# Six bias buffers, early state stores and a moved value cache copy in a hybrid decoder layer

### What is the reference?

```python
h = rmsnorm(x, g_pre_mix)
z = h @ w_in                       # rq, rk, rv, rg, aq, ak, av
...
S_new, ro = retention_chunk(ret_state, rq, rk, rv, log_g)
...
bias = bias_k[jnp.minimum(jnp.maximum(dist, 0), nk)].transpose(2, 0, 1)
s = jnp.einsum('bnqhd,bnkhd->bnhqk', qs, kb) + bias
s = jnp.where(valid[None, :, None], s, -jnp.inf)
m = jnp.max(s, axis=-1)
p = jnp.exp(s - m[..., None])
...
k_all = jnp.concatenate([k_buf.astype(ak.dtype), ak], axis=1)
v_all = jnp.concatenate([v_buf.astype(av.dtype), av], axis=1)
k_new, v_new = k_all[:, T:], v_all[:, T:]
...
mix = jnp.concatenate([ro, ao], axis=-1) @ w_out
x = x + rmsnorm(mix, g_post_mix)
h = rmsnorm(x, g_pre_ffn)
gu = h @ w_gu
f = (jax.nn.silu(gate) * up) @ w_down
x = x + rmsnorm(f, g_post_ffn)
```

### What was edited?

There are six bias buffers in place of three; the first three lie where the distance table and its row lay. The biases of heads 0 to 2 are read in the query stage, right behind the store of the table, for which SyncE now waits there, and GpSimd adds their padding ahead of the group norm. The two states are stored, and the decode distance table is loaded, ahead of the loads of bias 3 to 5. `xres` lies over the new buffers and is loaded after the last head's scores. The eight transfers of the value cache copy are issued with down block 6, behind blocks 2 to 5 and ahead of blocks 6 and 7.

```diff
--- before.py
+++ after.py
@@ -299,7 +299,7 @@
 
 
     FREE = W + 4 * SLOT
-    bias = [mem.at(f"bias{i}", [128, NKEY], FREE + i * 4 * NKEY) for i in range(3)]
+    bias = [mem.at(f"bias{i}", [128, NKEY], at + i % 3 * 4 * NKEY) for i, at in enumerate(3 * [ZS] + 3 * [FREE])]
     pad = mem.at("pad", [128, NKEY], TURN_Q)
     LEAD = 128 - SHORT
     S_led = [mem.at("S_sb0", [128, LEAD + NKEY], FREE + 3 * 4 * NKEY), mem.at("S_sb1", [128, LEAD + NKEY], KV + RK_OFF + MATE * 4 * WID)]
@@ -361,7 +361,7 @@
     gn_sum, gn_mean, oc_ready, oc_squared, gn_sqsum, gn_var, gn_rstd, on_ready, og_ready, mixr_ready = map(
         sem, ("gn_sum", "gn_mean", "oc_ready", "oc_squared", "gn_sqsum", "gn_var", "gn_rstd", "on_ready", "og_ready", "mixr_ready"))
     kept, new_rows_stored, kv_stored = sem("kept"), sem("new_rows_stored"), sem("kv_stored")
-    pad_landed, bias_landed, bias_ready = sem("pad_landed"), sems("bias_landed", 3), sem("bias_ready")
+    pad_landed, bias_landed, bias_ready = sem("pad_landed"), sems("bias_landed", len(bias)), sem("bias_ready")
     K_landed, V_landed, ds_landed, Q_set = sem("K_landed"), sem("V_landed"), sem("ds_landed"), sem("Q_set")
     rel_t_set, rel3_landed, rel_t_ready = sem("rel_t_set"), sem("rel3_landed"), sem("rel_t_ready")
     rel_t_hi_ready, rel_t_lo_ready, ds_ready = map(sem, ("rel_t_hi_ready", "rel_t_lo_ready", "ds_ready"))
@@ -578,7 +578,6 @@
                     sp.dma_start(x_dec[:, :, :], A["x_dec"]).then_inc(x_landed[t % 3], 16)
 
 
-            COPY_AFTER = (unit_of(RQ, 0), unit_of(AV, 1))
             copies = []
             COPY_ROWS = (L - DEC_T) // 8
             for new, old in (("ks_sample", "cache_k"), ("vs_sample", "cache_v")):
@@ -617,16 +616,22 @@
             def rest_of(cache):
                 return A[cache][REST:L, :].rearrange("(g x) c -> g (x c)", x=16)[:, WIDE * WID:].rearrange("g (x c) -> g x c", x=4)
 
-            tab_on_its_way = False
+            def load_bias(h):
+                if h >= len(bias):
+                    sp.wait_ge(E_ready, h - len(bias) + 1)
+                for at, n, cols in ((EVEN_W, OTHER_KEYS, slice(0, OTHER_KEYS)), (0, SEQ // 2, slice(OTHER_KEYS, NKEY))):
+                    sp.dma_start(bias[h % len(bias)][:, cols], bass.AP(tensor=tab.tensor, offset=h * TABW + at, ap=[[1, 128], [1, n]])).then_inc(bias_landed[h % len(bias)], 16)
+
             for n in range(RING_W, UNITS):
                 load_piece(n)
-                if n in COPY_AFTER:
+                if n == unit_of(RQ, 0):
                     for _ in range(8):
                         copy_window()
-                    if not tab_on_its_way:
-                        sp.wait_ge(row_ready, 3)
-                        sp.dma_start(tab, row[:, :]).then_inc(tab_stored, 16)
-                        tab_on_its_way = True
+                    sp.wait_ge(row_ready, 3)
+                    sp.dma_start(tab, row[:, :]).then_inc(tab_stored, 16)
+                    sp.wait_ge(tab_stored, 16)
+                    for h in range(3):
+                        load_bias(h)
                 if n == unit_of(AK, 3):
                     sp.wait_ge(own_out, 1)
                     sp.dma_start(pad[:, :], A["c_pad"]).then_inc(pad_landed, 16)
@@ -640,34 +645,23 @@
                         sp.dma_start(rel3[i * ROWS:i * ROWS + ROWS, :], A["rel_rows"]).then_inc(rel3_landed, 16)
                     sp.dma_start(whose[:, :], A["c_whose"]).then_inc(rel3_landed, 16)
 
-            def load_bias(h):
-                if h >= 3:
-                    sp.wait_ge(E_ready, h - 2)
-                for at, n, cols in ((EVEN_W, OTHER_KEYS, slice(0, OTHER_KEYS)), (0, SEQ // 2, slice(OTHER_KEYS, NKEY))):
-                    sp.dma_start(bias[h % 3][:, cols], bass.AP(tensor=tab.tensor, offset=h * TABW + at, ap=[[1, 128], [1, n]])).then_inc(bias_landed[h % 3], 16)
-
-
+            for i, (out, S) in enumerate((("state_p", S_own), ("state_s", S_dec))):
+                sp.wait_ge(state_ready, 2 * i + 2)
+                sp.dma_start(A[out], S[:, :, :]).then_inc(state_stored, 16)
+            sp.wait_ge(mixr_ready, 2)
+            sp.wait_ge(state_stored, 32)
+            sp.dma_start(dist_s_in[:, :, :], A["c_dist_s"]).then_inc(ds_landed, 16)
             sp.wait_ge(*used(UNITS - QUARTERS - 1))
-            for h in range(3):
+            for h in range(3, len(bias)):
                 load_bias(h)
             sp.wait_ge(*read(last_of(AK)))
             sp.dma_start(A["k_mine"], akT[:, :, NKEY - OWN:NKEY + DEC_T]).then_inc(kv_stored, 16)
-            for i, (out, S) in enumerate((("state_p", S_own), ("state_s", S_dec))):
-                sp.wait_ge(state_ready, 2 * i + 2)
-                sp.dma_start(A[out], S[:, :, :]).then_inc(state_stored, 16)
-
-            load_bias(3)
-            sp.wait_ge(mixr_ready, 2)
-            sp.wait_ge(state_stored, 32)
-            load_bias(4)
-            sp.dma_start(dist_s_in[:, :, :], A["c_dist_s"]).then_inc(ds_landed, 16)
 
             sp.wait_ge(zs_scaled, 1)
             sp.dma_start(A["vs_sample"][L - DEC_T:L, :], zs[AV][:, :]).then_inc(new_rows_stored, 16)
 
             sp.wait_ge(z_done, AV_FROM + 1)
             sp.dma_start(K_T[:, :, :, 256:320], A["cache_kT"][:, :, :, 256:320]).then_inc(K_landed, 16)
-            load_bias(5)
             load_bias(6)
             load_bias(7)
 
@@ -688,7 +682,7 @@
                 sp.dma_start(wd[n % len(wd)][:, :, :], A["w_down"][n]).then_inc(wd_landed[n % len(wd)], 16)
 
 
-            sp.wait_ge(tab_stored, 16)
+            sp.wait_ge(E_ready, NH)
             sp.dma_start(xres[:, :, :], A["x_mine"]).then_inc(xres_landed, 16)
             sp.wait_ge(*used(UNITS - 1))
             for d in range(KT):
@@ -708,6 +702,9 @@
             for n in range(len(gu), FT):
                 load_gu(n)
             for n in range(2, KT):
+                if n == len(wd):
+                    for _ in range(8):
+                        copy_window()
                 load_down(n)
             for i, ks in enumerate(Y_ON_DVE):
                 sp.wait_ge(y_ready, i + 1)
@@ -775,6 +772,14 @@
             pool.tensor_tensor(rqT[:, :, :], spun[:, :, :], swung[:, :, :], ALU.add).then_inc(rqT_ready, 1)
 
 
+            def add_padding(h):
+                i = h % len(bias)
+                pool.wait_ge(bias_landed[i], 32 * (h // len(bias) + 1))
+                pool.tensor_tensor(bias[i][:, :], bias[i][:, :], pad[:, :], ALU.add).then_inc(bias_ready, 1)
+
+            pool.wait_ge(pad_landed, 16)
+            for h in range(3):
+                add_padding(h)
             for i, (rows, o) in enumerate(((128, oc), (DEC_T, oc_s))):
                 pool.wait_ge(gn_var, i + 1)
                 pool.tensor_tensor(gn[0:rows, i, 4, :], gn[0:rows, i, 3, :], mhalf[0:rows, :], ALU.pow).then_inc(gn_rstd, 1)
@@ -784,12 +789,7 @@
                 pool.tensor_tensor(o[0:rows], o[0:rows], heads(g_row[0:rows, :]), ALU.mult).then_inc(og_ready, 1)
 
 
-            def add_padding(h):
-                pool.wait_ge(bias_landed[h % 3], 32 * (h // 3 + 1))
-                pool.tensor_tensor(bias[h % 3][:, :], bias[h % 3][:, :], pad[:, :], ALU.add).then_inc(bias_ready, 1)
-
-            pool.wait_ge(pad_landed, 16)
-            for h in range(NH):
+            for h in range(3, NH):
                 if h == 4:
                     pool.wait_ge(ds_landed, 16)
                     pool.tensor_copy(dist_s[:, ROUND_ON_POOL, :], dist_s_in[:, ROUND_ON_POOL, :]).then_inc(ds_ready, 1)
@@ -1213,7 +1213,7 @@
                 ps = S_banks[h % 2]
                 if h < 2:
                     dve.memset(S_led[h][:, 0:LEAD], 0.0)
-                dve.tensor_tensor_reduce(S_sb[h % 2][:, :], ps, bias[h % 3][:, :], -1.0, 3e38,
+                dve.tensor_tensor_reduce(S_sb[h % 2][:, :], ps, bias[h % len(bias)][:, :], -1.0, 3e38,
                                          ALU.add, ALU.min, accum_out=least[:, h:h + 1]).then_inc(E_ready, 1)
 
             def decode_bias_rows():
```

### What did one profiled run look like?

The page is one execution under the profiler, slowest core; times in us unless marked ns, Lnnn a source line. Parts: engine busy times, 40 slices in busy tenths (PEclk is TensorE's granted clock), DMA queues, the critical chain, the costliest instruction groups (busy, mean ns, idle before and its releaser), DMA issues.

```text
span 401.7 us, 6689 instructions; the slowest of 8 cores (398.7 to 401.7 us)
## 1 busy us (share of the span) xinstructions
PE 389.3 (97%) x2864; PEld 345.7 (86%) x2864; DVE 147.3 (37%) x314; ACT 93.2 (23%) x183; POOL 69.4 (17%) x61
## 2 busy tenths in 40 slices
PE   8999999999999999999989999989999999999992
PEld 8678876777789999989767769989999999999992
DVE  1778789512133544543423322045212221200004
ACT  3766213000000613002155222435000000021110
POOL 1078546300002000303516100000000000000002
PEclk9999999999999999989999999999999999999998
DMA  6965209994049689864895628999999999925001
GB/s 173 308 228 165 104 1 271 158 166 142 0 170 290 258 171 156 165 190 110 217 219 140 212 112 235 326 332 332 336 345 339 344 344 335 345 82 212 2 2 55
DMA packets 21552, 81.27 MB, mean 202 GB/s; under 512 B 5102, under 2 KB 8942, under 8 KB 17193
## 3 DMA queue, kind: packets, MB, share of 16 engines
q1 hardware_dynamic: 21378, 80.70, 68.5%
q10 hardware_dynamic: 144, 0.14, 0.1%
HBM read 79.14 MB, written 10.02 MB: 222 GB/s over the span
## 4 chain that ended last, share of the span: by engine, by line
PE 88%; DMA 4%; DVE 3%; ACT 3%; SPq 0%; issue 0%
PE psum L1410 38%; PE psum L1684 19%; PE psum L1696 10%; PE psum L1626 4%; PE psum L1355 2%; DMA w_raw<-w_in 2%; PE psum L1383 2%; DMA x_in<-x_win 2%; PE psum L1559 2%; PE psum L1513 1%; PE psum L1526 1%; PE psum L1479 1%; PE psum L1428 1%; PE psum L1540 1%; PE psum L1339 1%; ACT w_hi L841 1%
## 5 line engine op out<-in xcount | busy, mean ns | idle before, releaser
L1684 PE MATMUL psum<-h,gu 128*128 128x136 f32 x704 | 82.2, 279 | 1.1 <-ACT h L964 1.1
L1684 PEld LDWEIGHTS psum<-h,gu 128*128 128x128 f32 x704 | 81.8, 190 | 1.4 <-issue 1.3
L1410 PE MATMUL psum<-w_hi,h_hi 128*128 128x512 f32 x160 | 66.2, 414 | 0.0
L1410 PE MATMUL psum<-w_hi,h_lo 128*128 128x512 f32 x160 | 63.2, 395 | 0.0
L1410 PE MATMUL psum<-w_lo,h_hi 128*128 128x512 f32 x160 | 63.0, 394 | 0.0
L1696 PE MATMUL psum<-f_t,wd 128*128 128x136 f32 x352 | 40.9, 279 | 0.0
L1696 PEld LDWEIGHTS psum<-f_t,wd 128*128 128x128 f32 x352 | 40.8, 190 | 0.0
L841 ACT ACTIVATE w_hi<-w_raw,g_pre_mix_t 128x512 fp32r<-128x512 f32 x32 | 21.0, 714 | 81.7 <-DMA w_raw<-w_in 81.7
L1410 PEld LDWEIGHTS psum<-w_hi,h_hi 128*128 128x128 f32 x160 | 30.1, 188 | 7.3 <-issue 0.9
L1410 PEld LDWEIGHTS psum<-w_hi,h_lo 128*128 128x128 f32 x160 | 30.0, 188 | 7.0
L1410 PEld LDWEIGHTS psum<-w_lo,h_hi 128*128 128x128 f32 x160 | 30.2, 189 | 5.5
(11 more groups left out here) (211 smaller groups left out, 489.2 us busy)
## 6 DMA issues: line engine op xcount, KB each, us to landing
gu<-w_gu SPq DMA_DIRECT2D x22, 1024.0 KB, 18.0
wd<-w_down SPq DMA_DIRECT2D x8, 1408.0 KB, 22.8
w_raw<-w_in SPq DMA_DIRECT2D x15, 512.0 KB, 5.7
w_two<-w_in SPq DMA_DIRECT2D x6, 1024.0 KB, 9.8
wo<-w_out SPq DMA_DIRECT2D x8, 512.0 KB, 10.0
ks_sample<-cache_k SPq DMA_DIRECT2D x8, 510.0 KB, 20.8
vs_sample<-cache_v SPq DMA_DIRECT2D x8, 510.0 KB, 17.3
x_in<-x_win SPq DMA_DIRECT2D x7, 512.0 KB, 5.7
```

The source lines that it names most:

```text
L1410: mm = pe.matmul(out, x, w, start=(k, m) == (0, 0), stop=(k, m) == (KT - 1, len(terms) - 1))
L1684: mm = pe.matmul(gate_up_bank(i, n)[:, 0:NT], gu[n % len(gu)][:, i, k, :], h2[:, k, :], start=(k == 0), stop=(k == KT - 1))
```

### How fast was the old version?

| What | Value |
|---|---|
| Time, median of 3 runs | 403.41 us (403.14 to 404.3) |
| Profiled execution: its own time | 403.52 us |
| Profiled execution: span of the slowest core (core 4) | 401.7 us |
| TensorE busy | 389.3 us (97%) |
| VectorE, ScalarE, GpSimd busy | 147.3, 93.2, 69.4 us |
| HBM read, written by a core | 79.14 MB, 10.02 MB |

### Faster or slower?

New time over old: 1.0029, so close to no change.

The changed kernel takes 405.01 us as a median of 21 runs, the kernel before 404.15 us as a median of 21 runs beside it. The ratio is 1.0029, with a 95% interval of 1.0018 to 1.0041: slower by 0.3%, or 1.2 us. Executions in which one die ran disturbed are left out of this and of all later ratios. The profiled execution took 406.63 us, the span of its slowest core (core 3) is 404.8 us.

A forecast was written before the change was run, and what follows sets the result against it. TensorE was taken as the bound, busy for 389.3 of 401.7 us. No gain was counted for the early loads, and 0.5 us for the wait for block 6: 403.4 + 0.5 = 403.9 us, range 402.2 to 407.2 us.

The forecast's parts named there:

- the value cache copy stands in the DMA queue ahead of down blocks 6 and 7: Near the path's end: blocks 6 and 7 lie behind the moved copy, so TensorE waits 0 to 2 us.
- The copy's end: Down stage: the moved copy starts near 351 us, takes about 30 us, and ends at 376 to 381 us.
- a wait of some 0.5 us: Down products: TensorE wants block 6 at 383.4 us, it lands at 380 to 385; most likely wait some 0.5 us.
- block 6 was to land 4.0 us behind the copy: Down blocks 6 and 7, 1.44 MB each, take 4.0 us at 360 GB/s; block 6 lands at 380 to 385.
- the early distance table feeds nothing that TensorE waits for: Early state stores and distance table: they feed nothing that TensorE waits for, so no gain was counted.
- an earlier bias does not bring the exponentials forward: Head 0's exponentials stand behind ScalarE's evacuation of the first value product; TensorE's 1.4 us wait stays, no gain.
- SyncE's new wait: Value stage: SyncE waits some 25 us for the table, where weights are needed much later.

### Why was the prediction right or wrong?

The change made the kernel slower by 0.29% (interval 0.18 to 0.41%), and the forecast was slower by 0.5 us, 0.12%, most likely within 0.3%. Direction and range held. In its working one term was too small and one step was wrong, and the two partly cancel. That the forecast came so close is in part luck: the moved copy alone costs 0.61%.

**The main cause: the value cache copy stands in the DMA queue ahead of down blocks 6 and 7.** That was forecast, with its mechanism. TensorE waits once, for block 6, 1.0 us as a mean of eight cores and 2.3 us on the slowest. With the copy moved alone the kernel took 1.0061 times as long as before; with the copy put back and all else of the change kept, 0.9969 times. With twelve transfers ahead of the block instead of eight, the wait became 13.0 us as a mean and the time 421.81 us. The Trainium skill, page "DMA: Bandwidth & Descriptors", section "Queues, rings and completion order", has each DMA engine take the descriptors of a queue in ring order; the traces agree, as block 6 landed behind the copy's last transfer on all eight cores, by 4.0 to 7.5 us.

**The copy's end was placed rightly.** Forecast: 376 to 381 us, from the copy's 30 us in its old place. Measured: 373.6 to 381.0 us on the eight cores, 377.5 us as a mean. The forecast took its rate from the same copy in its old place; weight loads move about twice as fast (324 GB/s against 150 GB/s).

**The step that failed is the term "a wait of some 0.5 us" for block 6, which was too small.** On the mean core the wait was 1.0 us, and in the time the moved copy alone cost 0.61%, or 2.5 us of 404. Two things were mis-sized in it.

First, block 6 was to land 4.0 us behind the copy, priced as 1.44 MB at 360 GB/s. It landed 5.9 us behind it as a mean. Weights moved there at 330 GB/s, by which the block takes 4.4 us, an estimate from that rate; the rest of the 5.9 us stays open.

Second, the wait was priced by its likeliest size on one core. It differs from core to core (0 to 2.3 us), and the time is that of the slowest of eight: with the copy moved alone the mean of the eight spans rose by 1.1 us, and the longest by 2.3 us. The clock can add to it: with GpSimd's early padding adds put back to their old place, a wait of 2.2 us on one core stretched the down products by 4.1 us, at a granted clock of 0.66 in the 5 us behind it.

**The step that the early distance table feeds nothing that TensorE waits for was wrong.** Before the change VectorE stood 1.0 to 4.1 us for that table, ahead of a copy out of PSUM that TensorE's next transposes needed. TensorE waited up to 1.1 us on four of eight cores, and on the profiled slowest core not at all; that core's rows were read as if they spoke for all. The traces tie the two waits to each other: in the kernel before, and again with the copy moved alone, TensorE waited on the cores where VectorE stood over 3.0 us for the table, and about as long as it stood over that (4.1 us gave 1.1 us, 3.6 us gave 0.6 us, 2.6 us gave none). With the change, neither wait is left, and the stretch from the first score product to the last takes 35.4 to 35.5 us on each core, before 35.4 to 36.9 us. With the copy put back and the early biases, state stores and table kept, the kernel is 0.31% faster than before (interval 0.05 to 0.56%).

**How that 0.3% is shared between the table and the biases stays open.** In the kernel before, the table was put ahead of the bias loads of heads 3 and 4 and nothing else changed. It then landed 3.5 us earlier and VectorE waited for it no more, but head 3's bias came 8.6 us later on the slowest core, VectorE and then TensorE waited for that (TensorE up to 2.0 us), and the kernel took 1.0063 times as long. With the whole change but a late table the ratio was 1.0106 (1.0062 to 1.015). There VectorE stood at most 1.8 us for the table and TensorE none for it; the loss that the trace shows is one core on which VectorE's rounding of the table took 8.20 us beside four padding adds of GpSimd, and TensorE stood 4.3 us. The late table is not needed for such a stall: with the early table and twelve transfers ahead of block 6, the rounding took 4.96 us on one core, and TensorE stood 1.1 us.

**The step that an earlier bias does not bring the exponentials forward was right.** TensorE's 1.4 us wait for ScalarE's exponentials of head 0 stands unchanged on all eight cores, with biases that land some 90 us earlier. **SyncE's new wait** for the store of the bias table, forecast as 25 us without effect, took 22.0 us, and TensorE waited for no weights behind it.

**A cost that was not forecast, and too small to be seen in the time:** the early padding adds stretch VectorE's four weight splits from 2.7 to 6.2 us. With these adds put back behind the group norm the splits took 2.7 us on all cores, and the ratio to the kernel before was 1.0032 (1.0011 to 1.0053), in place of 1.0029.

**What stays open besides:** in the profiled executions TensorE's granted clock fell for 3.4 us between 172 and 178 us on one core of the kernel before and on three of the changed one, the slowest among them each time, at some 1.5 us a core. No run shows what brings it on or whether the change has a part in it.

### What carries over to other kernels?

A transfer that nobody waits for still has a price: the time that it keeps the next needed transfer in the same queue. Compare its end plus the next transfer's duration with the moment at which the consumer wants that, on every core; slack that comes out near zero is a loss for a program whose time is that of its slowest core. And an order of loads changes value as a whole: moved ahead of two bias loads alone, the table only passed its wait on to head 3's bias.

### What did the runs show of the hardware?

- Copies from HBM to HBM moved 144 to 190 GB/s per core (bytes counted once) between 355 and 370 us of the changed kernel, with the DMA engines 85 to 113% busy, where weight loads moved 327 to 348 GB/s in its slices from 263 to 344 us. A transfer of 510 KB cost 3.0 us of queue time.
- GpSimd adds of two tensors hold up VectorE: four splits of 0.7 us took 6.2 us beside three adds (5.84 us), and one rounding cast of 0.83 us took 8.20 us beside four (6.61 us). The Trainium skill, page "SBUF — State Buffer", section "SBUF: two separate sides", calls the port pair that the two share "an exclusive lock", held for a whole instruction. The traces agree: the adds end at 140.25, 142.33 and 144.41 us, and the first three splits each 0.55 us behind one of them; the cast ends 0.69 us behind the last of its four adds, and did not get in between them.
- After a wait of 2.2 us TensorE's granted clock was 0.66 over 5 us on one core, and 1.00 on another (the changed kernel's core 3) after one of 2.3 us. In a wait of 14.7 us it went to 0.50.
- TensorE's granted clock can also fall with no wait just ahead: on core 3 of the changed kernel it was 0.72 from 175 to 180 us, with TensorE busy for all of the 10 us ahead.
